# A four-layer decoder step on 8 cores: SiLU moved to ScalarE in two branches, more pooled rows, the full v of the last block later

## The diff under test

- Branches A and C: ScalarE evaluates SiLU itself, from the PSUM bank; the product on VectorE goes, and so do the factors 0.5. Branch B keeps its two steps.
- The ring `pm` has 8 tiles instead of 3, laid over `yB`, branch B's result; the ring `tmp` has 10 tiles instead of 8.
- In the second half, the full v (scale and shift of the LayerNorm) of the last block and of the samples is made after the second of the four channel blocks of branch A, in buffers of its own laid over `rstd`, instead of in stage V in a `tmp` tile.

```diff
-RINGS = {"bank": 7, "side": 1, "tmp": 8, "pm": 3, "sq": 4, "small": 2}
+RINGS = {"bank": 7, "side": 1, "tmp": 10, "pm": 8, "sq": 4, "small": 2}
...
-                group("p_ag", k, ("a_sg",) + k, (f,))
+                group("p_ag", k, ("a_si",) + k, (f,))
...
-                    group("p_cg", k, ("c_sg",) + k, (f,))
+                    group("p_cg", k, ("c_si",) + k, (f,))
...
+        self.v7 = self.over("v7", [128, W], F32, "rstd", 0)
+        self.vS = self.over("vS", [NS, W], F32, "rstd", 4 * W)
...
-            "pm": [sb("pm%d" % i, [128, W], BF16) for i in range(RINGS["pm"])],
+            "pm": [self.over("pm%d" % i, [128, W], BF16, "yB", 1024 * i) for i in range(RINGS["pm"])],
...
-                        e.activation(out=th[:, 0:n], in_=got("bank", "p_ag", *k)[:, 0:n], func=AF.Tanh, scale=0.5).then_inc(S["a_th"], 1)
+                        e.activation(out=si[:, 0:n], in_=got("bank", "p_ag", *k)[:, 0:n], func=AF.Silu).then_inc(S["a_si"], 1)
...
-                            e.activation(out=th[:, 0:n], in_=got("bank", "p_cg", *k)[:, 0:n], func=AF.Tanh, scale=0.5).then_inc(S["c_th"], 1)
+                            e.activation(out=si[:, 0:n], in_=got("bank", "p_cg", *k)[:, 0:n], func=AF.Silu).then_inc(S["c_si"], 1)
...
                         if h == 1 and blk >= 7:
-                            ins = e.tensor_scalar(out=g[0:rows, :], in0=g[0:rows, :], scalar1=mv[0:rows, i, 0:1], scalar2=y[0:rows, i:i + 1], op0=ALU.subtract, op1=ALU.mult)
...
-                            step(e.tensor_tensor(out=g[0:rows, :], in0=g[0:rows, :], in1=self.lnv[0:rows, 0, :], op=ALU.mult), "small")
...
-                            o = g if blk < 8 else self.vS
-                            e.tensor_tensor(out=o[0:rows, :], in0=g[0:rows, :], in1=self.lnv[0:rows, 1, :], op=ALU.add).then_inc(S["v_full"], 1)
+                            o = self.v7 if blk == 7 else self.vS
+                            e.tensor_scalar(out=o[0:rows, :], in0=g[0:rows, :], scalar1=mv[0:rows, i, 0:1], scalar2=y[0:rows, i:i + 1], op0=ALU.subtract, op1=ALU.mult)
...
-                        e.wait_ge(*at("a_th", *k))
-                        silu(th[:, 0:n], th[:, 0:n], got("bank", "p_ag", *k)[:, 0:n], "a_sg")
...
-                        e.scalar_tensor_tensor(out=self.yb[0][:, m, c0:c0 + n], in0=acc[:, 0:n], scalar=0.5, in1=th[:, 0:n], op0=ALU.mult, op1=ALU.mult).then_inc(S["ya"], 1)
+                        e.wait_ge(*at("a_si", *k))
+                        e.tensor_tensor(out=self.yb[0][:, m, c0:c0 + n], in0=acc[:, 0:n], in1=si[:, 0:n], op=ALU.mult).then_inc(S["ya"], 1)
...
+                    if h == 1 and m == 1:
+                        e.wait_ge(*at("v_n", l, 1, 1))
+                        e.wait_ge(S["lnv_in"], 32 * (l + 1))
+                        for v, rows in ((self.v7, 128), (self.vS, NS)):
+                            step(e.tensor_tensor(out=v[0:rows, :], in0=v[0:rows, :], in1=self.lnv[0:rows, 0, :], op=ALU.mult), "d_samp")
+                            e.tensor_tensor(out=v[0:rows, :], in0=v[0:rows, :], in1=self.lnv[0:rows, 1, :], op=ALU.add).then_inc(S["v_full"], 1)
...
-                            silu(th[:, 0:n], th[:, 0:n], got("bank", "p_cg", *k)[:, 0:n], "c_sg")
                             e.wait_ge(*at("yc_b", *k))
-                            e.wait_ge(*at("c_sg", *k))
-                            e.tensor_tensor(out=self.yb[1][:, g - 1, c0:c0 + n], in0=t[:, 0:n], in1=th[:, 0:n], op=ALU.mult).then_inc(S["yc"], 1)
+                            e.tensor_tensor(out=self.yb[1][:, g - 1, c0:c0 + n], in0=t[:, 0:n], in1=si[:, 0:n], op=ALU.mult).then_inc(S["yc"], 1)
```

More of the change, by code:

```diff
@@ L67, in batches_of @@
     return (b[0:4], b[4:])
-def tile_of(h, col):
-    return max(i for i, (c0, n, n_p) in enumerate(TILES[h]) if c0 <= col)
 def after(l, h):
@@ L125, in marks @@
             self.mark(kind, *key)
[L127 to L132, removed]
     def take(self, ring, kind, key, freed_by):
@@ L213, in unit @@
                 out = h == 1 and blk >= 7
-                self.tmp("v", k, ("v_out", l, blk) if out and blk == 7 else ("v_full", l, blk) if out else ("vb",) + k)
-                marks(("v_ge", "vb"), *k)
+                self.tmp("v", k, ("v_n", l, h, bi) if out else ("vb",) + k)
+                mark("v_ge", *k)
+                if blk < 8:
+                    mark("vb", *k)
                 if out:
                     mark("v_full", l, blk)
-                    if blk == 7:
-                        self.dma("v_out", (l, blk), self.place[("tmp", "v") + k])
             mark("v_n", l, h, bi)
@@ L229, in unit @@
                 group("p_ab", k, ("a_ab",) + k, (f,))
-                self.tmp("a_th", k, ("ya",) + k)
+                self.tmp("a_si", k, ("ya",) + k)
                 self.tmp("a_ah", k, ("a_z",) + k)
                 self.tmp("a_cv", k, ("ya",) + k)
-                marks(("a_th", "a_sg", "a_ah", "a_z", "a_cv", "a_c1", "a_c0", "a_ab", "ya"), *k)
+                marks(("a_si", "a_ah", "a_z", "a_cv", "a_c1", "a_c0", "a_ab", "ya"), *k)
             mark("zc", l, h, m)
@@ L256, in unit @@
                     k = (l, h, g - 1, ti)
-                    group("p_cg", k, ("c_sg",) + k, (f,))
+                    group("p_cg", k, ("c_si",) + k, (f,))
                     group("p_yc", k, ("yc_b",) + k)
-                    self.tmp("c_th", k, ("yc",) + k)
+                    self.tmp("c_si", k, ("yc",) + k)
                     self.tmp("yc_b", k, ("yc",) + k)
-                    marks(("c_th", "c_sg", "yc_b", "yc"), *k)
+                    marks(("c_si", "yc_b", "yc"), *k)
         if h == 1:
@@ L375, in at @@
         return self.S[name], value
-    def out(self, kind, *key):
-        return self.S[self.P.at[(kind,) + key][0]]
     def got(self, ring, kind, *key):
@@ L460, in alloc @@
                      "lnv_in", "bias_in", "ws_in", "zero_set", "d_start", "small", "d_samp", "d_conv", "d_pool", "d_norm", "d_mod", "d_prep",
-                     "vs_out", "zo_out", "co_out", "y_out", "d2d_out"):
+                     "v_out", "zo_out", "co_out", "y_out", "d2d_out"):
             self.S[name] = sem(name)
@@ L471, in alloc @@
         self.bah = sb("bah", [128, L, 8])
-        self.psh = sb("psh", [128, L * 4])
-        self.pbh = sb("pbh", [128, L * 4])
+        self.pbs = sb("pbs", [128, L * 4])
         self.gsP = sb("gsP", [128, 8])
@@ L485, in alloc @@
         self.mixS = sb("mixS", [128, 4, NS])
-        self.vS = self.over("vS", [NS, W], F32, "st")
         self.smp = sb("smp", [128, 2, NS])
@@ L757, in act @@
                         k = (l, h, m, ti)
-                        th = tile("tmp", "a_th", *k)
+                        si = tile("tmp", "a_si", *k)
                         e.wait_ge(*at("p_ag", *k))
-                        e.activation(out=th[:, 0:n], in_=got("bank", "p_ag", *k)[:, 0:n], func=AF.Tanh, scale=0.5).then_inc(S["a_th"], 1)
+                        e.activation(out=si[:, 0:n], in_=got("bank", "p_ag", *k)[:, 0:n], func=AF.Silu).then_inc(S["a_si"], 1)
                         ah = tile("tmp", "a_ah", *k)
@@ L781, in act @@
                             k = (l, h, g - 1, ti)
-                            th = tile("tmp", "c_th", *k)
+                            si = tile("tmp", "c_si", *k)
                             e.wait_ge(*at("p_cg", *k))
-                            e.activation(out=th[:, 0:n], in_=got("bank", "p_cg", *k)[:, 0:n], func=AF.Tanh, scale=0.5).then_inc(S["c_th"], 1)
+                            e.activation(out=si[:, 0:n], in_=got("bank", "p_cg", *k)[:, 0:n], func=AF.Silu).then_inc(S["c_si"], 1)
                             t = tile("tmp", "yc_b", *k)
@@ L787, in act @@
                             e.activation(out=t[:, 0:n], in_=got("bank", "p_yc", *k)[:, 0:n], func=AF.Identity,
-                                         bias=self.pbh[:, l * 4 + g - 1:l * 4 + g], scale=self.psh[:, l * 4 + g - 1:l * 4 + g]).then_inc(S["yc_b"], 1)
+                                         bias=self.pbs[:, l * 4 + g - 1:l * 4 + g], scale=self.col(O_PS + l * 4 + g - 1)).then_inc(S["yc_b"], 1)
                 for ti, (c0, n, n_p) in enumerate(tiles):
@@ L925, in dve @@
         e.tensor_scalar(out=self.bah[:, :, :], in0=self.colsT[:, O_BA:O_BA + L * 24].rearrange("p (l c) -> p l c", l=L)[:, :, 16:24], scalar1=0.5, scalar2=None, op0=ALU.mult)
-        step(e.tensor_scalar(out=self.psh[:, :], in0=self.colsT[:, O_PS:O_PS + 16], scalar1=0.5, scalar2=None, op0=ALU.mult), "d_start")
-        step(e.tensor_tensor(out=self.pbh[:, :], in0=self.colsT[:, O_PB:O_PB + 16], in1=self.psh[:, :], op=ALU.mult), "d_start")
+        step(e.tensor_tensor(out=self.pbs[:, :], in0=self.colsT[:, O_PB:O_PB + 16], in1=self.colsT[:, O_PS:O_PS + 16], op=ALU.mult), "d_start")
         modulation(0, 0)
@@ L964, in dve @@
                         if h == 1 and blk >= 7:
-                            ins = e.tensor_scalar(out=g[0:rows, :], in0=g[0:rows, :], scalar1=mv[0:rows, i, 0:1], scalar2=y[0:rows, i:i + 1], op0=ALU.subtract, op1=ALU.mult)
```

(30 more changed lines are left out.)

## What the kernel has to compute

```python
# per layer, x: tokens x 1024, branch width 512, 4 layers
h = rmsnorm(x) * (1 + scale(c)) + shift(c)
a_b, a_c, a_h, a_g, b_u, b_v, b_g, c_x, c_g, m_a, m_b, m_c = split(h @ w_in)
conv_out = short_conv(a_c * a_h)                          # width 3
y_a = a_b * conv_out * silu(a_g)                          # branch A
v   = layernorm(gelu(b_v), lnv_g, lnv_b)                  # an output for the last 128 tokens and the samples
y_b = spatial_gate(gelu(b_u), v) * silu(b_g)              # branch B
pm  = trailing_mean(c_x) - c_x                            # windows 2, 4, 8, 16, one per group of 128 channels
y_c = (pm @ pool_w + pool_b) * pool_scale * silu(c_g)     # branch C
merged = sigmoid(m_a)*(y_a @ w_br0) + sigmoid(m_b)*(y_b @ w_br1) + sigmoid(m_c)*(y_c @ w_br2)
x = x + gate(c) * (merged @ w_out)
```

## Baseline

| | |
|---|---|
| time, median of 3 runs | 2640.18 us (2638.0 to 2641.98) |
| the profiled execution: its time, its span | 2641.26 us, 2639.7 us |
| spans of the 8 cores | 2618.8 to 2639.7 us |
| busy: TensorE, VectorE, ScalarE | 2413.3 us (91%), 1660.2 us (63%), 819.3 us (31%) |
| mean granted clock of TensorE, slowest core | 0.973 |

### Profiler output for the unedited kernel

The page is one execution under the profiler, slowest core; times in us unless marked ns, Lnnn a source line. Parts: engine busy times, 40 slices in busy tenths (PEclk is TensorE's granted clock), DMA queues, the critical chain, the costliest instruction groups (busy, mean ns, idle before and its releaser), DMA issues.

```text
span 2639.7 us, 44132 instructions; the slowest of 8 cores (2618.8 to 2639.7 us)
## 1 busy us (share of the span) xinstructions
PE 2413.3 (91%) x14312; PEld 1314.7 (50%) x14312; DVE 1660.2 (63%) x3330; ACT 819.3 (31%) x1550; POOL 100.5 (4%) x193
## 2 busy tenths in 40 slices
PE   1899999889999999998999999988999999998996
PEld 0344445556644444655654444555664444465663
DVE  1774577745767457774576646775567755777558
ACT  1332232322323223332333322333223332323332
POOL 0000000000000000000000000000000000000000
PEclk9899999999999999999999999999999999999998
DMA  8764454544443535445344445454444333542433
GB/s 176 128 109 66 84 103 88 82 77 85 83 79 72 105 64 100 78 60 107 65 80 81 82 79 96 73 78 80 82 81 81 64 65 65 96 74 46 81 65 129
DMA packets 53646, 223.50 MB, mean 85 GB/s; under 512 B 14960, under 2 KB 22000, under 8 KB 29872
## 3 DMA queue, kind: packets, MB, share of 16 engines
q0 software_dynamic: 27216, 194.52, 43.2%
q1 hardware_dynamic: 26208, 26.15, 3.3%
HBM read 405.14 MB, written 12.00 MB: 158 GB/s over the span
## 4 chain that ended last, share of the span: by engine, by line
PE 79%; DVE 9%; DMA 5%; issue 4%; ACT 2%; DVEq 0%; ACTq 0%; SPq 0%; POOLq 0%
PE bk L524 55%; PE bk L673 11%; PE bk L685 7%; PE bk L570 3%; DMA sb_slot<-wa 3%; DMA sb_xT<-xp 2%; PE side L542 2%; DVE sb_tmp L1054 2%; ACT sb_sq L725 2%; DVE sb_tmp L858 1%; DVE sb_xT L893 1%; DVE sb_small L951 1%; PE bk L633 1%; DVE sb_vb L962 1%; DVE sb_pm L1062 0%
## 5 line engine op out<-in xcount | busy, mean ns | idle before, releaser
L524 PE MATMUL bk<-sb_hT,sb_slot 128*128 128x512 bf16 (+2 forms) x8960 | 1695.7, 342 | 35.1 <-DVE sb_tmp L858 32.8
L524 PEld LDWEIGHTS bk<-sb_hT,sb_slot 128*128 128x128 bf16 x8960 | 880.2, 99 | 741.2 <-issue 74.8
L1134 DVE SCALAR_TENSOR_TENSOR sb_tmp<-sb_tmp,bk 128x512 f32<-128x512 f32 (+2 forms) x480 | 277.7, 584 | 480.2 <-PE bk L673 411.8
L809 ACT ACTIVATE sb_tmp<-bk 128x512 f32<-128x512 f32 (+2 forms) x480 | 247.2, 515 | 825.7 <-PE bk L524 723.6
L685 PE MATMUL bk<-sb_mg,sb_slot 128*128 128x512 bf16 (+2 forms) x1280 | 226.0, 338 | 0.5 <-DVE sb_xT L1176 0.5
L685 PEld LDWEIGHTS bk<-sb_mg,sb_slot 128*128 128x128 bf16 x1280 | 124.9, 98 | 99.4 <-issue 1.1
L858 DVE SCALAR_TENSOR_TENSOR sb_tmp<-sb_tmp,bk 128x512 f32<-128x512 f32 (+2 forms) x240 | 139.5, 581 | 53.9 <-ACT sb_tmp L799 42.8
L1220 POOL DMA_DIRECT2D sb_slot<-wm x160 | 84.9, 531 | 2166.3 <-PE bk L524 1524.4
L673 PE MATMUL bk<-sb_yB,sb_slot 128*128 128x384 bf16 (+2 forms) x640 | 138.5, 339 | 6.7 <-DMA sb_slot<-wm 6.7
L673 PE MATMUL bk<-sb_yA,sb_slot 128*128 128x384 bf16 (+2 forms) x640 | 140.0, 342 | 0.0
L766 ACT ACTIVATE sb_tmp<-sb_zbuf,sb_colsT 128x512 f32<-128x512 f32 (+2 forms) x80 | 58.2, 728 | 257.8 <-DVE sb_zbuf L999 257.8
(11 more groups left out here) (106 smaller groups left out, 1564.4 us busy)
## 6 DMA issues: line engine op xcount, KB each, us to landing
sb_slot<-wm POOLq DMA_DIRECT2D x160, 1024.0 KB, 8.8
sb_slot<-wa POOLq DMA_DIRECT2D x24, 1024.0 KB, 11.7
sb_xT<-xp SPq DMA_DIRECT2D x2, 2048.0 KB, 48.1
yp<-sb_xT SPq DMA_DIRECT2D x4, 1024.0 KB, 4.1
sb_xT<-xp SPq DMA_DIRECT2D x2, 1536.0 KB, 22.8
yp<-sb_xT SPq DMA_DIRECT2D x4, 768.0 KB, 3.5
sb_lnv<-lnv SPq DMA_DIRECT2D x8, 256.0 KB, 13.5
sb_st<-spool SPq DMA_DIRECT2D x4, 480.0 KB, 22.3
```

The lines of the kernel that those rows point to most:

```text
L524: ins = e.matmul(bk, weights(kc), self.hT[:, kc, c0:c0 + wd], start=kc == 0, stop=kc == KC - 1)
L809: e.activation(out=gt[:, 0:n], in_=got("bank", "p_gt", *k)[:, 0:n], func=AF.Tanh, scale=0.5).then_inc(S["gt"], 1)
L1134: e.scalar_tensor_tensor(out=gt[:, 0:n], in0=gt[:, 0:n], scalar=1.0, in1=got("bank", "p_br", *k)[:, 0:n], op0=ALU.add, op1=ALU.mult).then_ ...
```

## Timing with the edit

Faster: a run takes 2.8% less time than it did.

| | before | after |
|---|---|---|
| time, median | 2640.69 us (10 runs) | 2568.62 us (10 runs) |
| ratio, 95% interval | | 0.972 [0.971, 0.973] |
| profiled execution: span of the slowest core | 2639.7 us | 2566.4 us |
| TensorE busy / idle in that span | 2413.3 / 226.4 us | 2389.1 / 177.3 us |

The kernel became 72 us faster. In some executions, before and after alike, the cores of one die ran at a lower clock; the ratio leaves those out.

A forecast was written before the change was run, and what follows sets the result against it. The prediction took TensorE, busy 91% of the span, as the bound. From 2640 us it took 41 for waits and 14 for slow matmuls, added 3 for table loads: 2588 us, range 2570 to 2615.

The forecast's parts named there:

- Where TensorE waits, and that these waits go: Stages V, A, C: TensorE's 16 waits for the SiLU product, 32.8 us before projections, 8.1 before pool matmuls; all 41 go.
- the release of the bank by ScalarE: Branches A and C: ScalarE's SiLU frees the PSUM bank itself, so TensorE need not wait for VectorE's product; within the 41 us.
- a ring of waits: Largest wait: VectorE's scan idle 4.18 us for a pooled row, then TensorE 4.13 us for VectorE; eight rows cut one half.
- the shorter VectorE: Per group and second half VectorE loses three products, the first of 0.55 us; no separate saving counted.
- The matmuls at the lower clock: Slow matmuls after long waits: 3 to 4 us per layer, 14 us in all, most of which come back.
- Waits that were said to stay: TensorE's waits for weights and for branch B's gate stay as they were; no saving counted.
- The full v: It leaves the V to A boundary for a stretch with slack; no separate size given.
- Table loads: SiLU needs two loads per half, 16 in all, on ScalarE, which has slack; charged 3 us.
- The rival in which SiLU and its neighbours Copy and Identity load a table at every turn: In A and C, loads at every change cost about 100 us, giving 2700 us; slower was given 0.05.

## Review

### Why the prediction was right on the direction and too small in size

**The main cause.** In stage C of the second half of each layer VectorE was slower than TensorE: with SiLU in two steps, and nothing else to hold it up, it took 8.44 us per group (one of four blocks of channels) against TensorE's 7.50. It also released the gate's PSUM bank only behind the scans of the next group, and so TensorE waited. The longest of these waits were followed by matmuls at the lower clock. Moving SiLU to ScalarE cut VectorE to 6.65 us per group and released the PSUM bank without VectorE. Both were needed. With the other parts of the change in place and SiLU in two steps, the kernel took 2618.2 us; with the early release but a VectorE instruction of the same length put back, 2614.1 us; with VectorE's work gone but the bank released by its next product, 2589.2 us; with both, 2568.6 us. Of the 50 us between the first and the last, the release alone gives about 4, the lighter VectorE alone 29 (26 to 33 by single runs), and the other 17 come only when both are there.

**Where TensorE waits, and that these waits go: right.** The prediction took off the 32.8 and 8.1 us in which TensorE waited for VectorE's SiLU product, and placed them in second halves. They are gone, and stages A and C of the second halves give 64 of the 73 us.

**Why they go: half right.** The prediction gave the credit to the release of the bank by ScalarE and to eight pooled rows that cut a ring of waits, and mentioned the shorter VectorE beside it. The release alone is worth 4 us, and with it in place the VectorE instruction alone cost 45 us. The rows are worth nothing once SiLU is on ScalarE: with three of them the kernel took 2569.1 us. That does not say that they were idle beside the two-step SiLU: with SiLU in two steps, the rows, the larger ring of tiles and the moved full v together still made the kernel 0.991 of before, about 24 us, and the two later waits of stage C were gone. How much of that is the rows' was not run. Once VectorE has time to spare, it makes up for a row's wait. Of the 72 us, SiLU on ScalarE alone, in the kernel before, gives 60.

**The matmuls at the lower clock: the term that was mis-sized.** The prediction counted 3 to 4 us per layer, 14 us in all. TensorE's busy time fell by 24.2 us for the same matmuls. In stages A and C of the second halves it fell by 4.0 to 6.8 us per layer, 23 us in all; in layer 1 by 1.8 us in A and 4.9 us in C. The estimate rested on the matmuls behind one wait, 24 in 6.47 us, and a guess for the others. It took 4 us for these 24 at full pace. The same 24 took 3.69 us elsewhere in the same stage, so they were 2.8 us too long and not 2.4, and the slow matmuls behind the last wait of stage C and in stage A came on top. The difference between the busy time of stage C, 35.35 us, and the same matmuls at full pace, 30.4 us, could have been worked out from the kernel before, shape by shape. These 10 us are the largest miss, about half of the 19 us between forecast and measurement. With them the forecast would have been 2578 us, still above the 2568.6 measured. The rest is 8 us of idle time, 5 of them in the waits of the next step, and the charge for table loads.

**Waits that were said to stay: wrong.** The prediction said that the waits for branch B's gate stay. But 5.1 us in which mixing matmuls of branch B waited for the helper that makes the SiLU product belonged to branch C: these waits lie in first halves, right behind stage C, where the banks were still held by the last gates of C. One line number serves three branches. The waits went with the others. They came back, 5.0 us, when branches A and C made SiLU in two steps again. They stayed away when only a VectorE instruction of the same length was put back, and when only the bank was released late, so either half of the change ends them. VectorE's own waits and products for branch B's gate did stay, and TensorE did not wait for them.

**The full v: right in direction.** The prediction said it leaves the V to A boundary for a stretch with slack. Made in stage V again, it costs a wait of 1.9 us in each second half and 2577.4 us in all, 8.8 us more. But the stretch has slack only with the lighter VectorE: with SiLU in two steps, TensorE waited 0.6 to 1.8 us there in each second half, and with the instruction of the same length put back 1.7 to 1.9 us.

**Table loads: the number right, the charge too high.** There are 16 new loads of 1,283 ns, two per half. ScalarE's timeline of the changed kernel at the start of branch B:

```profile
1112.26 1.28 ACT L781 ACT_TABLE_LOAD   x1 [1.78 <-PE bk L509]
1113.56 0.49 ACT L781 ACTIVATE sb_tmp<-bk 128x384 f32<-128x384 f32 x1
```

The load begins only when TensorE's result is there, and the activation follows it at once, so it is 1.30 us late. TensorE's waits for branch B's mixing behind it grew from 1.1 to 1.4 us over the whole span, against the 3 us charged. The rival in which SiLU and its neighbours Copy and Identity load a table at every turn did not come about. (It set 12.4 us of ScalarE against 7.8 us of TensorE per group; TensorE's pace measured 7.50.) The Trainium skill, ScalarE: Activation LUTs, section What ACT_TABLE_LOAD costs, gives 1,283 ns for a load and 1,380 ns for a drain with it, 2.66 us per switch. By the load's own length the trace agrees; the switch as a whole took 1.30 us here, and the measurement decides.

**The sum.** Idle time that goes: 41 predicted, 49.1 measured, of which 46.0 carried the SiLU product as releaser. Lower clock: 14 predicted, 24.2 measured. Loads: 3 charged; the one wait that grew behind them grew by 0.3 us. That is 52 against 73 us on the profiled spans, 72 by the medians.

**What stays open.** Which of the two branches carries how much was not tried: VectorE's lag passes from stage A into stage C, and the traces show only where TensorE waits in the end. The larger ring of tiles was not tried alone either. With the full v back in stage V the changed kernel took 2577.4 us, and SiLU alone 2580.9 us: about 3 us are left for the rows, the ring and the new buffers together.

### What to carry to other kernels

When a matmul waits for an instruction that releases a buffer, compare the pace of the two engines over the stage before crediting the release: an instruction of the same length put back without the release tells them apart. Price a stall with the slow matmuls behind it, from the stage's busy time against the same shapes at full pace. A releaser's line in a helper belongs to several stages, so look up when the wait happens.

### What the runs showed of the hardware

The longest wait of stage C in each second half of the kernel before, 3.1 to 4.4 us, was followed by slow matmuls: behind the one of 4.13 us the granted clock was 0.55 over 6.3 us. With the VectorE instruction put back, eight matmuls of 384 columns took 2.76 us after a wait of 2.60 us, at a granted clock of 0.50, and 1.46 us elsewhere: the lower of the two levels, 1.2 and 2.4 GHz. The length of the wait alone did not decide it. Behind a wait of 2.48 us at the start of stage A the granted clock was 0.72 over the next 6 us in layer 1, and 1.00 behind one of the same length in layer 3. Behind all four waits of 1.89 us in stage C the matmuls ran at full pace. Over the whole kernel 49.1 us less of idle time came with 24.2 us less of busy time, so each microsecond of removed wait gave back about half a microsecond more on average.

SiLU cost ScalarE the same as tanh: 594 ns each in branch A at 512 columns. Tanh and Gelu (in its tanh form) share one table load over the whole kernel before. SiLU does not share theirs: the changed kernel has 16 loads more. Copy and Identity run beside either without a load.
